# Last projection computed channel-major, g_ffn moved to the gathered slots, and ring loads and a table load reordered, in a hybrid-mixer and expert layer

## The chip, the cores and the metric

The kernel runs on one core of a Trainium2 chip. Five engines work side by side, each with its own instruction stream, and meet on semaphores: TensorE (PE, with its weight loads PEld), VectorE (DVE), ScalarE (ACT), GpSimd (POOL) and SyncE (SP), whose stream here issues the DMAs. The metric is the device time of one execution in microseconds. The kernel before takes 448.52 us (median of three runs, 448.43 to 449.1).

## The reference

One layer over 256 tokens (T) of 1024 channels (D), all in float32:

```python
u = rms_norm(x, g_mix)
z = u @ w_in                                  # 1024 -> 6144: six segments of 1024
h = rg_lru(conv4(u_rnn)); y_a = (h * gelu(u_gelu)) @ w_rnn_out
c = conv31(c_val * sigmoid(c_gate)); y_b = silu(layer_norm(c)) @ w_conf_out
h = x + (sigmoid(z_ga) * y_a + sigmoid(z_gb) * y_b) @ w_out
t = rms_norm(h, g_ffn)                        # router and experts read this
group = argmax(softmax(t @ w_group_router + b)); two of that group's 8 experts by t @ w_expert_router + b
out = h + sum over the two: weight * (silu(t @ w_gate[e]) * (t @ w_up[e])) @ w_down[e]
out = rms_norm(out, g_final)
```

There are 32 experts of width 256; each has three float32 matrices of 1 MiB, so the experts alone are 96 MiB, and the mixer's projections another 36 MiB.

## The kernel before

**Mixer (0 to 225 us).** The 36 panels of 1 MiB (1024 rows by 256 columns: `w_in`, then `w_rnn_out`, `w_conf_out`, `w_out`, four panels each) stream through four slots of the ring. A float32 product is made from three reduced products: each weight and each operand is split into a high part and a low remainder (`split_products`, L1501 to L1503). ScalarE copies the high part of a panel (`weight_hi`, L729); the low part is the difference, taken for some panels by VectorE in one instruction (`weight_lo`, L1004, 128x2048) and for others by GpSimd in two (L678, 128x1024 each). Panels of index `K_WOUT + 2` and `K_WOUT + 3`, the last two of `w_out`, have theirs on GpSimd. The layer norm's mean over channels is a product with a matrix of ones: GpSimd and VectorE first sum eight channel chunks to two (L1130 is the last of these adds, 128x512), and TensorE sums two parts (`channel_sums`, L1563).

**Last projection and routing (200 to 235 us).** The product with `w_out` has tokens on partitions: for each panel p and each half tc of the tokens 24 matmuls of 256 columns. VectorE adds the product to x (L1191, names `hres<-hres,ps`, eight times). ScalarE squares each sum with an accumulator (L894). TensorE transposes h back, 128x128 at a time (`h_transposes`, L1603), ScalarE copies the transposes out of PSUM (L900), and TensorE multiplies them with the 36 router columns `wrt` (`logits`, L1611). Before that VectorE scales `wrt` by g_ffn in eight instructions (L1196, 128x36 each), which stand in its stream behind the fourth add; TensorE waits for them (`dve_gw`) ahead of its first logits, behind the third panel. VectorE also makes hn = h * g_ffn (L1183), ScalarE scales it by the root mean square (L915), and TensorE copies h into four PSUM pairs with an identity (L1645), where the experts' outputs are later summed. Then comes the routing, a chain of small VectorE instructions from L1215 on.

**Experts (235 to 433 us).** Tokens are gathered into slots by products with a selection matrix (L1707), ScalarE copies the slots out of PSUM into `xslot` (L937 128x256, L942 128x512), and gate and up (L1748), then down (L1806) follow for five groups of experts. Which experts come in which order is known only after routing (`dve_order`), except for the first 24 matrices. The expert matrices are 96 units of 1 MiB. The first 22 (`RING`) are loaded as the mixer's buffers die, each to a place of its own. Unit 22 takes the place of unit 0 again, unit 23 that of unit 1, and so on; SP waits for the matmuls that last read a place (`place_free`), and from unit 24 on also for `dve_order`. SP's stream is in order: a load that waits holds all behind it. In the profile such an issue has the engine SPq.

**End (433 to 445 us).** The last down product is scaled by ScalarE in two halves (L969), scattered to tokens, added, normalised and stored. ScalarE's table for the square root is loaded (L692) between the two halves.

The functions and classes of edits that matter below: `weight_lo`, `channel_sums`, `squares`, `take_hT`, `ffn_gain`, `h_transposes`, `logits`, `second_slots`, and SP's `load_unit` and `place_free`.

Of the kernel before, what the change touches and what calls it, by code (L numbers as in the profile page):

```python
# [28 lines left out]
P = 128  # L29
# [70 lines left out]

LAP_END = SPAN_UNITS // RING * RING
# [10 lines left out]

def landed(n):


    return sum(16 * len(unit_places(m)) for m in same_place(n) if m <= n)
# [12 lines left out]
GAIN_PLACE, OUT_PLACE = RING - 2, RING - 1  # L129

# [27 lines left out]
def build(nc, x, g_mix, w_in, rnn_conv_w, rnn_conv_b, lru_w_r, lru_b_r, lru_w_i, lru_b_i, lru_a_param,  # L158
# [23 lines left out]
    with stack:  # L182
# [8 lines left out]
        extra = sb("extra", [P, 2, PANEL])  # L191
        ident = sb("ident", [P, P])
# [16 lines left out]
        ssp = sb("ssp", [P, TC, SEG])  # L209
# [31 lines left out]
        with ExitStack() as alias:  # L241
            gffn = sb("gffn", [P, D], F32, alias)
# [89 lines left out]
        pe_hT = sem("pe_hT")  # L332
        act_hT = sem("act_hT")
        dve_gw = sem("dve_gw")
        pe_logit = sem("pe_logit")
        dve_rstd2 = sem("dve_rstd2")
        dve_hg = sem("dve_hg")
# [20 lines left out]
        pe_gu_half = sem("pe_gu_half")  # L358
        pe_gu = sem("pe_gu")
# [82 lines left out]

        def by_stride(row):
            return row.rearrange("p (k a) -> p a k", k=KC)
# [42 lines left out]
        def _(sp):  # L487
            for tc in range(TC):
                sp.dma_start(hres[:, tc, :], x_v[:, tc, :]).then_inc(x_in[tc], 16)
            def load_unit(n, experts=None):  # L490
# [8 lines left out]
                else:  # L499
                    src = {GATE: w_gate, UP: w_up, DOWN: w_down}[part][0, bass.ds(experts[0], 1), :, :]  # L500
                    sp.dma_start(dst, src.rearrange("a (p k) n -> p (a k n)", p=P)).then_inc(full, 16)
# [22 lines left out]
            for k in range(NMIX):  # L524
# [23 lines left out]
                if k == K_GB:  # L548
# [3 lines left out]
                    sp.dma_start(brt[:, NG:], bcast(b_expert_router, 0, P)).then_inc(router_in, 16)  # L552

# [12 lines left out]
            sp.wait_ge(dve_yb, 1)  # L566
            sp.dma_start(gffn[:, :], bcast(g_ffn, 0, P)).then_inc(gffn_in, 16)
# [120 lines left out]
        def _(act):  # L688
# [25 lines left out]
            def take_conformer(k):  # L714

                if k % 2 and k > 3:
                    act.wait_ge(dve_cmul, k // 2 * 2 - 2)
                for j in range(2):
# [169 lines left out]
            def squares(p):  # L888
                for tc in range(TC):
                    act.wait_ge(dve_h, 2 * p + tc + 1)  # L890
                    n = 2 * p + tc
                    if n >= 3:
                        act.wait_ge(act_ssq, TC + n - 2)
                    act.activation(lnw[:, n % 3, :], hres[:, tc, p * PN:(p + 1) * PN], ACT.Square,  # L894
                                   accum_out=ssp[:, tc, p:p + 1]).then_inc(act_ssq, 1)

            def take_hT(p):
                for c in (2 * p, 2 * p + 1):
                    act.wait_ge(pe_hT, c + 1)
                    act.activation(actT[:, c, :], ps[:, c % 2, 0:T], ACT.Copy).then_inc(act_hT, 1)  # L900

            ready(ACT.Sqrt, 1)
            for p in range(SEG):
                squares(p)
                if p:
                    take_hT(p - 1)
            act.wait_ge(dve_var, 1)
            act.activation(stat[:, 4:6], stat[:, 2:4], ACT.Sqrt).then_inc(act_std, 1)
            take_hT(SEG - 1)
            act.wait_ge(dve_rstd2, 1)  # L910
            act.wait_ge(dve_hg, 2 * SEG)
            for half in range(2):
                cols = slice(half * D // 2, (half + 1) * D // 2)
# [935 lines left out]
```

## Time and profile before

| | before |
|---|---|
| median of three runs | 448.52 us |
| the profiled execution | 446.73 us |
| its span in the trace | 445.0 us |
| mean granted TensorE clock | 0.985 |
| TensorE busy | 420.6 us (95%) |
| VectorE busy | 237.7 us (53%) |
| ScalarE busy | 193.7 us (44%) |
| GpSimd busy | 156.9 us (35%) |
| HBM read | 141.91 MB, 321 GB/s over the span |

The profiled execution is 0.4% shorter than the median of the timed runs. All times below are from the start of its span. The 40 slices of the page, 11.1 us each, show two stages: up to slice 20 the DMA moves 94 to 298 GB/s and TensorE is 88 to 99% busy; from slice 22 on the DMA moves 407 to 427 GB/s and stays there to the end. The busy share of TensorE counts pipelined matmuls and does not tell by itself which of the two sets the pace of a stage; the waits do.

### The profile page before, as it was taken

Reading aid. Unit: us, or ns where it says so; the run is one execution under the profiler, and the core shown is the slowest. Engines: PE = TensorE matmul, PEld = TensorE weight load, DVE = VectorE, ACT = ScalarE, POOL = GpSimd, SP = SyncE. Lnnn points to the kernel's source line nnn. Section 1 sums busy time; section 2 is a strip of 40 time slices with the busy share of each in tenths; the row PEclk is TensorE's granted clock in tenths of the full one; section 3 lists DMA queues with packets and bytes.
Section 4 is the critical chain, followed back from the end, with each engine's and each line's share of the span. In section 5 each row is a group of like instructions: output and inputs, shape, how many; then the busy total and the mean of one; then the engine's idle time right before and its main releaser. Section 6 shows DMA issues by size and latency. Waiting matters only on the chain.

```text
span 445.0 us, 9308 instructions
## 1 busy us (share of the span) xinstructions
PE 420.6 (95%) x3704; PEld 341.3 (77%) x3704; DVE 237.7 (53%) x535; ACT 193.7 (44%) x301; POOL 156.9 (35%) x97
## 2 busy tenths in 40 slices
PE   8999999999999899999999899979879999999993
PEld 8899999998999899999976556624545576576841
DVE  3789999999999976884565321111102112111115
ACT  7774556849986399446253112110202022022004
POOL 4299998894999868006200000000000000000001
PEclk9999999999999999999999999997989999999998
DMA  8996888652765558968998999999999999999972
GB/s 285 298 286 231 292 295 295 214 190 94 191 203 190 177 202 284 339 229 330 422 407 327 426 421 422 418 415 415 418 422 421 422 420 420 422 419 420 414 312 94
DMA packets 58192, 143.53 MB, mean 323 GB/s; under 512 B 4852, under 2 KB 43772, under 8 KB 46888
## 3 DMA queue, kind: packets, MB, share of 16 engines
q1 hardware_dynamic: 58136, 142.96, 84.4%
q8 instruction: 29, 0.48, 0.4%
q14 instruction: 11, 0.09, 0.1%
q10 hardware_dynamic: 16, 0.00, 0.0%
HBM read 141.91 MB, written 1.05 MB: 321 GB/s over the span
## 4 chain that ended last, share of the span: by engine, by line
PE 51%; DVE 31%; DMA 8%; SPq 3%; issue 3%; ACT 2%; POOLq 0%; POOL 0%; DVEq 0%; ACTq 0%
DVE ps L1088 20%; PE ps L1748 12%; PE ps L1707 8%; PE ps L1806 7%; PE ps L1501 5%; PE ps L1502 5%; PE ps L1503 5%; DMA ring<-in_w_up 5%; DMA ring_high<-in_w_down 4%; PE ps L1679 3%; PE ps L1492 2%; SPq L520 1%; DVE ps L1101 1%; SPq L498 1%; DVE ps L1138 1%
## 5 line engine op out<-in xcount | busy, mean ns | idle before, releaser
L678 POOL TENSOR_TENSOR ring_r<-ring,ring_r 128x1024 fp32r<-128x1024 f32 x58 | 148.1, 2587 | 49.6 <-ACT ring_r L729 49.3
L1501 PE MATMUL ps<-u_hi,ring_r 128*128 128x256 f32 x368 | 102.3, 278 | 1.0 <-ACT bufC L817 0.5
L1502 PE MATMUL ps<-u_lo,ring_r 128*128 128x256 f32 x368 | 101.7, 276 | 0.0
L1503 PE MATMUL ps<-u_hi,ring_r 128*128 128x256 f32 x368 | 101.7, 276 | 0.0
L1088 DVE SCALAR_TENSOR_TENSOR ps<-cpad,par,ps 128x256 f32<-128x256 f32 x232 | 92.1, 483 | 1.1 <-ACT ps L762 1.1
L684 POOL TENSOR_TENSOR hres<-xslot,ring 128x512 f32<-128x512 f32 x1 | 1.3, 1265 | 226.7 <-ACT xslot L986 226.7
L1501 PEld LDWEIGHTS ps<-u_hi,ring_r 128*128 128x128 f32 x368 | 69.1, 188 | 1.9 <-ACT bufC L817 0.9
L729 ACT ACTIVATE ring_r<-ring 128x2048 fp32r<-128x2048 f32 x34 | 65.2, 1918 | 10.0 <-DMA ring<-in_w_in 4.9
L1502 PEld LDWEIGHTS ps<-u_lo,ring_r 128*128 128x128 f32 x368 | 69.2, 188 | 0.0
L1503 PEld LDWEIGHTS ps<-u_hi,ring_r 128*128 128x128 f32 x368 | 69.1, 188 | 0.0
L1366 DVE SCALAR_TENSOR_TENSOR y_lo<-ps,wslot,y_hi 128x1024 fp32r<-128x1024 f32 x9 | 11.5, 1283 | 68.5 <-ACT y_hi L928 68.5
L1381 DVE TENSOR_REDUCE wslot<-ps 32x1 f32<-32x2 f32 (+1 forms) x32 | 5.0, 156 | 76.3 <-PE ps L1762 75.6
L1748 PE MATMUL ps<-ring,xslot 128*32 128x256 f32 (+1 forms) x512 | 38.1, 387 | 4.8 <-DMA ring<-in_w_up 4.8
L1707 PEld LDWEIGHTS ps<-sel,hn 128*128 128x128 f32 x320 | 36.9, 192 | 6.8 <-issue 6.3
L1707 PE MATMUL ps<-sel,hn 128*128 128x128 f32 x320 | 40.0, 280 | 0.0
L949 ACT ACTIVATE sgate<-ps 128x256 f32<-128x256 f32 x10 | 3.8, 385 | 81.9 <-PE ps L1748 81.9
L1748 PEld LDWEIGHTS ps<-ring,xslot 128*32 128x32 f32 (+1 forms) x512 | 21.9, 119 | 19.8 <-DMA ring<-in_w_up 5.7
L1806 PE MATMUL ps<-ring,hidT 128*32 128x512 f32 (+1 forms) x176 | 32.9, 597 | 0.0
L1748 PE MATMUL ps<-ring_high,xslot 128*32 128x256 f32 (+1 forms) x320 | 25.1, 380 | 0.0
L1748 PEld LDWEIGHTS ps<-ring_high,xslot 128*32 128x32 f32 (+1 forms) x320 | 14.8, 118 | 10.2 <-issue 1.8
L937 ACT ACTIVATE xslot<-ps 128x256 f32<-128x256 f32 x20 | 7.7, 384 | 28.4 <-PE ps L1707 28.3
L1806 PEld LDWEIGHTS ps<-ring,hidT 128*32 128x32 f32 (+1 forms) x176 | 8.3, 116 | 15.2 <-issue 12.0
(297 smaller groups left out, 767.9 us busy)
## 6 DMA issues: line engine op xcount, KB each, us to landing
ring<-in_w_in SPq DMA_DIRECT2D x22, 1024.0 KB, 5.3
ring<-in_w_gate SPq DMA_DIRECT2D x16, 1024.0 KB, 13.6
ring_high<-in_w_gate SPq DMA_DIRECT2D x16, 1024.0 KB, 24.6
ring<-in_w_up SPq DMA_DIRECT2D x16, 1024.0 KB, 17.5
ring<-in_w_down SPq DMA_DIRECT2D x16, 1024.0 KB, 19.1
extra<-in_w_up SPq DMA_DIRECT2D x8, 1024.0 KB, 25.7
ring<-in_w_down SPq DMA_DIRECT2D x12, 512.0 KB, 15.2
ring<-in_w_rnn_out SPq DMA_DIRECT2D x4, 1024.0 KB, 5.0
```

What stands on the lines that cost most here:

```text
L678: gp.tensor_tensor(ring_r[:, MIX_SLOT + k % SEG, cols], ring[:, MIX_SLOT + k % SEG, cols], ring_r[:, HI_SLOT + k % SEG, cols].bitcast(F32) ...
L729: act.activation(ring_r[:, HI_SLOT + k % SEG, :], ring[:, MIX_SLOT + k % SEG, :], ACT.Copy).then_inc(act_whi, 1)
L1088: v.scalar_tensor_tensor(out=cpad[:, c, CONVW - 1:] if k == CONVW - 1 else conv_acc(i, j), in0=cpad[:, c, k:k + T], scalar=par[:, c, R_CCW ...
L1366: v.scalar_tensor_tensor(out=y_lo[:, :], in0=ps[:, 6:8, :].rearrange("p a b -> p (a b)"), scalar=wslot[:, pair:pair + 1], in1=y_hi[:, :].b ...
L1492: last = pe.matmul(ps[:, m, 0:T], w[:, k, m * P:(m + 1) * P], actT[:, k, :], start=(k == 0), stop=(k == KC - 1))
L1501: pe.matmul(dst, w_hi(k), x_hi(k), start=(k == 0), stop=False)
L1502: pe.matmul(dst, w_hi(k), x_lo(k), start=False, stop=False)
L1503: last = pe.matmul(dst, w_lo(k), x_hi(k), start=False, stop=(k == KC - 1))
L1679: last = pe.matmul(ps[:, 2 * tc + nn, :], selT[:, pair, tc * P:(tc + 1) * P], y[:, nn * 512:(nn + 1) * 512], start=False, stop=stop, skip_ ...
L1707: last = pe.matmul(dst, hn[:, tc, c * P:(c + 1) * P], sel[:, tc, pair * P:(pair + 1) * P].bitcast(F32), start=(tc == 0), stop=(tc == TC - 1))
L1748: last = pe.matmul(ps[width * j:width * (j + 1), 4, part * FE:(part + 1) * FE], xslot[:, k, j * width:(j + 1) * width], w[j][:, k, :], sta ...
L1806: last = pe.matmul(ps[width * j:width * (j + 1), 6 + nn, :], hidT[:, f, width * j:width * (j + 1)], w[j][:, at + nn * 512:at + (nn + 1) * ...
```

## The change

The kernel after keeps the same stages. Its parts are:

- **x transposed.** Four VectorE copies (`keep_raw`, 128x512 each) keep the transposed raw x, which TensorE has made in PSUM anyway, in the memory that held x by tokens (`hres`, now seen as `xT`).
- **Last projection channel-major.** Weights stand still and tokens stream; chunk c of 128 channels is 24 matmuls of 256 columns. The adds to x stay eight. The transposes of h and ScalarE's copies of them go; the logits of chunk c - 2 stand behind chunk c. The squares lose their accumulator: VectorE adds them up (L1209) and TensorE sums over channels with a column of ones.
- **Copies into PSUM.** The identity products are 16 of 128 columns instead of 4 of 512, and turn h back to tokens; ScalarE reads its input for hn from PSUM.
- **g_ffn.** It is no longer in hn: ScalarE's slot copies apply it per channel (`gcol`), 128 columns at a time, so 128x256 becomes two instructions and 128x512 four. The 512 KB broadcast of g_ffn goes, a small load by channels comes.
- **The place of `wrt *= g_ffn`.** The eight instructions now stand behind the first add, and TensorE waits for them behind the third chunk of eight.
- **Mean of the layer norm.** L1130 goes; TensorE sums four parts instead of two.
- **Ring.** Units 12 to 15, 18 to 20 are issued at other points of the mixer (the diff has them), and units 22 and 23 in two halves: the first when half of the first gate product is done (`pe_gate_part`), the second when all of it is.
- **Root's table.** ScalarE loads it ahead of the last two copies.

```diff
@@ SP
+FIRST_AGAIN = (RING, RING + 1)
+def pieces(n):
+    return 2 if n in FIRST_AGAIN else len(unit_places(n))
-                if k in (K_YB - 1, K_YB + 1):
-                    load_unit(2 * LOW + (k - K_YB + 1) // 2)
-                if K_WOUT - 1 <= k <= K_WOUT:
-                    if k == K_WOUT - 1:
-                        sp.wait_ge(pe_sum, 2)
-                    load_unit(2 * LOW + 2 + k - K_WOUT + 1)
+                if k == K_GA:
+                    load_unit(HIGH + 1)
+                if k in (K_YB - 1, K_YB):
+                    load_unit(2 * LOW + k - K_YB + 1)
+                if k == K_YB + 1:
+                    sp.wait_ge(pe_sum, 2)
+                    load_unit(2 * LOW + 2)
+                if k == K_WOUT - 1:
+                    load_unit(2 * LOW + 3)
+                if k == K_WOUT:
+                    sp.wait_ge(dve_ya, 1)
+                    load_unit(GAIN_PLACE)
-            sp.wait_ge(dve_yb, 1)
-            sp.dma_start(gffn[:, :], bcast(g_ffn, 0, P)).then_inc(gffn_in, 16)
-            sp.wait_ge(dve_hg, 2 * SEG)
-            load_unit(GAIN_PLACE)
-            sp.wait_ge(pe_h_in, 1)
-            for n in (HIGH, HIGH + 1):
-                load_unit(n)
-            for n in range(RING, SPAN_UNITS):
+            sp.wait_ge(pe_h_in, 2 * TC)
+            load_unit(HIGH)
+            for piece in range(2):
+                sp.wait_ge((pe_gate_part, pe_gu_half)[piece], (1, 2)[piece])
+                for n in FIRST_AGAIN:
+                    load_piece(n, piece)
+            for n in range(RING + 2, SPAN_UNITS):
@@ ScalarE
+            for c in range(KC):
+                act.wait_ge(dve_h, c + 1)
+                if c >= 3:
+                    act.wait_ge(dve_sq, c - 2)
+                act.activation(lnw[:, 1 + c % 2 if c else 0, :], xT[:, c, :], ACT.Square).then_inc(act_ssq, 1)
...
-                    act.activation(hn[:, tc, cols], hn[:, tc, cols], ACT.Copy, scale=stat[:, 6 + tc:7 + tc]
-                                   ).then_inc(act_scaled, 1)
+                    act.wait_ge(pe_h_in, TC * half + tc + 1)
+                    act.activation(by_stride(hn[:, tc, :])[:, half * P // 2:(half + 1) * P // 2, :],
+                                   ps[:, 2 * tc + half, :].rearrange("p (a k) -> p a k", k=KC), ACT.Copy,
+                                   scale=stat[:, 6 + tc:7 + tc]).then_inc(act_scaled, 1)
+            def slots_in(chunk, gathered):
+                return act.activation(xslot[:, chunk, :], gathered, ACT.Copy, scale=gcol[:, chunk:chunk + 1])
...
+                ready(ACT.Sqrt, 2)
                 act.wait_ge(dve_ws, (r + 1) * NE)
                 for half in range(2):
...
-                    if half == 0:
-                        ready(ACT.Sqrt, 2)
@@ VectorE
+            def keep_raw(b):
+                v.wait_ge(pe_uT, KC // 2)
+                v.wait_ge(act_xg, KC)
+                v.tensor_copy(xT[:, 2 * b:2 * b + 2, :].rearrange("p a b -> p (a b)"), ps[:, 4 + b, :]
+                              ).then_inc(dve_raw, 1)
...
-            v.tensor_tensor(lnw[:, 1:3, :], lnw[:, 1:3, :], cpad[:, 6:8, CONVW - 1:], ALU.add).then_inc(dve_chunks, 1)
...
+            for c in range(KC):
+                if c >= 2:
+                    v.wait_ge(act_ssq, TC + c)
+                    if c > 2:
+                        v.wait_ge(dve_sq, c - 2)
+                    v.tensor_tensor(lnw[:, 0, :], lnw[:, 0, :], lnw[:, 1 + (c - 1) % 2, :], ALU.add).then_inc(dve_sq, 1)
+                v.wait_ge(pe_wout, c + 1)
+                v.tensor_tensor(xT[:, c, :], xT[:, c, :], ps[:, 4 + c % 2, 0:T], ALU.add).then_inc(dve_h, 1)
+                if c == 0:
                     v.wait_ge(router_in, 64)
-                    for c in range(KC):
-                        v.tensor_scalar(wrt[:, c, :], wrt[:, c, :], par[:, c, R_GFFN:R_GFFN + 1], None, ALU.mult
+                    for k in range(KC):
+                        v.tensor_scalar(wrt[:, k, :], wrt[:, k, :], par[:, k, R_GFFN:R_GFFN + 1], None, ALU.mult
                                         ).then_inc(dve_gw, 1)
@@ TensorE
+            for c in range(KC):
+                if c >= 2:
+                    pe.wait_ge(dve_h, c - 1)
...
+                split_products(ps[:, 4 + c % 2, 0:T], lambda i: w_hi[:, i, cols], lambda i: w_lo[:, i, cols],
+                               lambda i: bufA_r[:, i, 0:T], lambda i: gateA_r[:, i, :], before=first_use
+                               ).then_inc(pe_wout, 1)
+                if c == 2:
                     pe.wait_ge(dve_gw, KC)
+                if c >= 2:
+                    logits(c - 2)
+            logits(KC - 2)
+            pe.wait_ge(dve_sq, KC - 2)
+            square_sum(0, True)
+            pe.wait_ge(act_ssq, TC + KC)
+            square_sum(1 + (KC - 1) % 2, False).then_inc(pe_ssq, 1)
+            logits(KC - 1).then_inc(pe_logit, 1)
+                            if u == pair == part == 0 and k == KC // 2 - 1:
+                                last.then_inc(pe_gate_part, 1)
```

The order of the instructions on three engines, where the diff alone does not show it. First VectorE from its last weight remainder (`ring_r<-ring,ring_r`) into the last projection. `hres<-hres,ps` are the adds to x, `wrt<-wrt,par` the eight multiplications of the router's columns. Before:

```order
L1004 TENSOR_TENSOR ring_r<-ring,ring_r 128x2048
L1191 TENSOR_TENSOR hres<-hres,ps 128x256 x4
L1196 TENSOR_SCALAR wrt<-wrt,par 128x36 x8
L1183 TENSOR_TENSOR hn<-hres,gffn 128x32x8 x2
L1191 TENSOR_TENSOR hres<-hres,ps 128x256 x2
```

After:

```order
L1019 TENSOR_TENSOR ring_r<-ring,ring_r 128x2048
L1211 TENSOR_TENSOR hres<-hres,ps 128x256
L1215 TENSOR_SCALAR wrt<-wrt,par 128x36 x8
L1211 TENSOR_TENSOR hres<-hres,ps 128x256
L1209 TENSOR_TENSOR lnw<-lnw 128x256
```

The eight multiplications have moved ahead of three of the adds, and L1183 is gone.

Second TensorE at the end of the projection: `ident,hres` are the transposes before and the copies into PSUM after, `wrt` the logits. Before:

```order
L1503 MATMUL ps<-ring_r,gateA_r 128x256
L1603 MATMUL ps<-ident,hres 128x128 x4
L1611 MATMUL ps<-wrt,actT 128x36 x4
L1603 MATMUL ps<-ident,hres 128x128 x4
L1611 MATMUL ps<-wrt,actT 128x36 x8
L1645 MATMUL ps<-hres,ident 128x512 x4
```

After:

```order
L1518 MATMUL ps<-bufA_r,ring_r 128x256
L1621 MATMUL ps<-wrt,hres 128x36 x4
L1627 MATMUL ps<-ones,lnw 128x1 x4
L1621 MATMUL ps<-wrt,hres 128x36 x2
L1664 MATMUL ps<-ident,hres 128x128 x16
```

Behind the last product stood eight transposes and twelve logits; now six logits and four sums of squares stand there.

Third SP, from the last loads of the mixer to the first whose place depends on the routing (`order_e`). Before:

```order
L501 DMA ring_out<-in_w_down 128x2048
L501 DMA ring_gain<-in_w_down 128x2048
L501 DMA extra<-in_w_up 128x2048 x2
L501 DMA ring<-in_w_down 128x2048 x2
L520 TENSOR_LOAD order_e
```

After:

```order
L513 DMA ring<-in_w_down 128x2048
L513 DMA ring_out<-in_w_down 128x2048
L513 DMA extra<-in_w_up 128x2048
L518 DMA ring<-in_w_down 128x1024 x4
L537 TENSOR_LOAD order_e
```

One load of each of `ring_gain` and `extra` now stands earlier in the stream, and units 22 and 23 are four half loads instead of two whole ones.

## Rows read from the trace of the kernel before

**Rows 1.** One-stretch view around the end of routing: busy time by engine, clock, DMA share, GB/s.

```profile
236.00:241.00 5.00, 5.00 (x65) 3.92 (x67) 3.25 (x16) 3.29 (x6) 0.00 (x0) 1.00 1.00 418
241.00:245.00 4.00, 4.00 (x64) 2.19 (x56) 1.02 (x5) 0.00 (x0) 0.00 (x0) 1.00 0.58 162
```

**Rows 2.** Timeline from 232 to 256: start, duration, engine, line, idle before in brackets.

```profile
238.90 3.66 PE L1748 MATMUL ps<-ring,xslot 128*32 128x256 f32 x64
...
242.62 1.19 SPq L501 DMA_DIRECT2D ring<-in_w_down  x2
...
245.06 3.98 SPq L501 DMA_DIRECT2D ring<-in_w_gate  x4
```

**Rows 3.** The stretch view later in the experts, columns as in the first group.

```profile
320.00:326.00 6.00, 1.36 (x10) 0.38 (x6) 0.00 (x0) 0.00 (x0) 0.00 (x0) 0.99 1.01 418
326.00:330.00 4.00, 3.82 (x22) 2.27 (x24) 0.00 (x0) 0.00 (x0) 0.00 (x0) 0.59 1.01 422
```

**Rows 4.** Timeline of VectorE from 108 to 165.

```profile
137.65 2.83 DVE L1130 TENSOR_TENSOR lnw<-lnw,cpad 128x512 f32<-128x512 f32 x1
...
154.17 2.35 DVE L1149 TENSOR_TENSOR cpad<-cpad,lnw 128x1024 f32<-128x1024 f32 x2
```

**Rows 5.** Timeline of VectorE from 158 to 180.

```profile
163.57 5.10 DVE L1161 TENSOR_TENSOR cpad<-cpad,lnw 128x1024 f32<-128x1024 f32 x2
```

**Rows 6.** Timeline of TensorE from 140 to 160.

```profile
142.78 0.59 PE L1563 MATMUL ps<-lnw,ones 128*128 128x256 f32 x2
```

**Rows 7.** Timeline of TensorE's weight loads from 135 to 162.

```profile
153.18 0.19 PEld L1501 LDWEIGHTS ps<-bufA_r,ring_r 128*128 128x128 f32 x1 [1.54 <-issue]
```

**Rows 8.** Source view of line 1196: durations in ns, least, median, most.

```profile
L1196 DVE TENSOR_SCALAR wrt<-wrt,par x8: 231/234/1664, 212.2 to 214.7; 128x36 f32<-128x36 f32 x8
```

**Rows 9.** Source view of line 678 from 203 to 214.5, columns as before.

```profile
L678 POOL TENSOR_TENSOR ring_r<-ring,ring_r x4: 2393/2406/3038, 203.7 to 211.5; 128x1024 fp32r<-128x1024 f32 x4
```

**Rows 10.** Timeline of VectorE from 198 to 226.

```profile
202.23 2.28 DVE L1004 TENSOR_TENSOR ring_r<-ring,ring_r 128x2048 fp32r<-128x2048 f32 x1
204.44 0.41 DVE L1191 TENSOR_TENSOR hres<-hres,ps 128x256 f32<-128x256 f32 x1
...
209.04 0.42 DVE L1191 TENSOR_TENSOR hres<-hres,ps 128x256 f32<-128x256 f32 x1 [2.42 <-PE ps L1503]
...
225.01 0.42 DVE L1191 TENSOR_TENSOR hres<-hres,ps 128x256 f32<-128x256 f32 x1 [2.42 <-PE ps L1503]
```

**Rows 11.** Timeline of VectorE from 216.5 to 236.

```profile
229.27 0.43 DVE L1215 SCALAR_TENSOR_TENSOR ps<-ps,stat,brt 128x36 f32<-128x36 f32 x2 [1.32 <-PE ps L1611]
```

**Rows 12.** Timeline of TensorE's weight loads from 216.5 to 236.

```profile
217.70 0.46 PEld L1603 LDWEIGHTS ps<-ident,hres 128*128 128x128 f32 x4
218.13 0.97 PEld L1611 LDWEIGHTS ps<-wrt,actT 128*128 128x128 f32 x8
```

**Rows 13.** Timeline of ScalarE from 216.5 to 236.

```profile
228.19 2.55 ACT L915 ACTIVATE hn<-hn,stat 128x512 f32<-128x512 f32 x4
```

**Rows 14.** Waits from 235 to 445: total us, times, longest.

```profile
PEld ps L1806 <- ACT xslot L942: 2.9, 5, 0.6
...
PE ps L1806 <- DMA ring_high<-in_w_down: 0.8, 1, 0.8
```

**Rows 15.** Groups of ScalarE by form: count, busy us, mean ns, idle before.

```profile
L937 ACT ACTIVATE xslot<-ps 128x256 f32<-128x256 f32 x20 | 7.7, 384 | 28.4 <-PE ps L1707 28.3
L942 ACT ACTIVATE xslot<-ps 128x512 f32<-128x512 f32 x10 | 6.0, 598 | 21.2 <-PE ps L1707 21.2
```

**Rows 16.** Timeline of ScalarE from 404 to 445.

```profile
434.24 1.28 ACT L692 ACT_TABLE_LOAD   x1
...
435.64 0.67 ACT L969 ACTIVATE y_hi<-ps,wslot 128x512 fp32r<-128x512 f32 x1
```

**Rows 17.** Timeline of VectorE from 0 to 27.

```profile
15.98 0.53 DVE L1041 COPY par<-ps 128x352 f32<-128x352 f32 x1
...
20.48 0.17 DVE L1055 TENSOR_SCALAR ps<-ps 128x8 f32<-128x8 f32 x1 [2.70 <-ACT ps L783]
```

More of the change, by code:

```diff
@@ L110, in same_place @@
     return [m for m in range(SPAN_UNITS) if place_of(m) == place_of(n)]
+def pieces(n):
+    return 2 if n in FIRST_AGAIN else len(unit_places(n))
 def landed(n):
-    return sum(16 * len(unit_places(m)) for m in same_place(n) if m <= n)
+    return sum(16 * pieces(m) for m in same_place(n) if m <= n)
 def last_in(n):
@@ L1053, in _ @@
                 v.tensor_tensor(cpad[:, c, CONVW - 1:], ps[:, c, 0:T], lnw[:, 0, :], ALU.mult).then_inc(dve_first, 1)
+            for b in range(3):
+                keep_raw(b)
             v.wait_ge(act_lexp, 1)
@@ L1558, in _, with channel_sums @@
                           ).then_inc(pe_lru, 1)
-            def channel_sums(count, bank, parts):
-                pe.wait_ge(dve_chunks, count)
-                pe.matmul(ps[:, bank, 0:T], ones[:, :], parts[:, 0, :], start=True, stop=False)
-                pe.matmul(ps[:, bank, 0:T], ones[:, :], parts[:, 1, :], start=False, stop=True).then_inc(pe_sum, 1)
+            def channel_sums(bank, parts):
+                for i, part in enumerate(parts):
+                    last = pe.matmul(ps[:, bank, 0:T], ones[:, :], part, start=(i == 0), stop=(i == len(parts) - 1))
+                last.then_inc(pe_sum, 1)
             def ga_bank(m):
@@ L1607, in logits, with tokens @@
-            def logits(p):
-                for c in (2 * p, 2 * p + 1):
-                    pe.wait_ge(act_hT, c + 1)
-                    for tc in range(TC):
-                        last = pe.matmul(ps[:, 2 + tc, 0:NG + NE], actT[:, c, tc * P:(tc + 1) * P], wrt[:, c, :],
-                                         start=(c == 0), stop=(c == KC - 1))
-                return last
-            for p in range(SEG):
-                wait_low(K_WOUT + p)
-                w_hi, w_lo = slot_kn(ring_r, HI_SLOT + p), slot_kn(ring_r, MIX_SLOT + p)
+            def tokens(c, tc):
+                return xT[:, c, tc * P:(tc + 1) * P]
@@ L1618, in _, with logits, square_sum @@
+            def logits(c):
+                pe.wait_ge(dve_h, c + 1)
+                for tc in range(TC):
+                    last = pe.matmul(ps[:, 6 + tc, 0:NG + NE], tokens(c, tc), wrt[:, c, :], start=(c == 0), stop=(c == KC - 1),
+                                     skip_group_check=True)
+                return last
+            def square_sum(part, first):
                 for tc in range(TC):
-                    if p:
-                        pe.wait_ge(dve_h, 2 * (p - 1) + tc + 1)
-                    tok = slice(tc * P, (tc + 1) * P)
@@ L1647, in _ @@
-            last.then_inc(pe_h_in, 1)
-            keep_warm(1)
+            for half in range(2):
+                for tc in range(TC):
+                    for j in range(KC // 2):
+                        last = pe.matmul(ps[:, 2 * tc + half, j * P:(j + 1) * P], tokens(KC // 2 * half + j, tc), ident[:, :],
+                                         start=(j == 0), stop=False, skip_group_check=True)
+                    last.then_inc(pe_h_in, 1)
             pe.wait_ge(dve_mask, TC)
```

138 lines of the change are left out of this document (51 added, 87 removed).

## The prediction

> **What bounds the kernel now.** I read the page first, then the stretches, the timelines of single engines where the change cuts in, and the waits of the last stage. Two stages have different limits. Up to 225 us TensorE sets the pace: chunks of the last projection follow each other at 2.42 + 0.42 = 2.84 us, and VectorE waits for each [rows 10]. The reader should see that the 2.42 us in the brackets are released by TensorE, never the other way. After routing the stream of expert matrices sets the pace: where TensorE has nothing, DMA still moves 418 GB/s, as from 320 to 326, when TensorE is busy for 1.36 us of 6 [rows 3]. Between the two lies a hole: from 236 to 241 DMA moves 418 GB/s, from 241 to 245 only 162 [rows 1] (the columns are the stretch, its length, busy time of PE, PEld, DVE, ACT, POOL and SP, the granted clock, the DMA share, GB/s). What was prefetched has landed by then, and SP's next loads are issued at 242.62, when the first gate product, 238.90 to 242.56, has let its place go [rows 2]. So whatever moves the end of that product moves the whole stream behind it, and with it the end.
>
> A third thing matters here: VectorE and GpSimd hinder each other. Two equal pairs of VectorE instructions, 128x1024, take 2.35 us while GpSimd does nothing and 5.10 us while it works [rows 4, 5]. An add of 128x512, for which half of 1.17 would do, took 2.83 [rows 4]. Of the eight small multiplications of `wrt` the first took 1.664 us and the median 0.234 [rows 8]: it began at 212.2, and GpSimd's four instructions of 2.4 us, back to back, were then in their last [rows 9]. Adds that read PSUM took 0.41 to 0.42 in the middle of the same GpSimd work [rows 10].
>
> The Trainium skill (SBUF — State Buffer, section "SBUF: two separate sides") says that the port pair which VectorE and GpSimd share is an exclusive lock, held for a whole instruction by whoever starts first, and that the other blocks entirely; the 1.664 us agree. By it one multiplication at a time would slip in between two GpSimd instructions, and the eight would be done at about 215.0, TensorE's stand below would be 6.0 us and the sum 0.5 us larger; my sum goes by the rows.
>
> **The change part by part**, against the profiled execution of 446.73 us (span 445.0).
>
> 1. *Start.* Four copies of 128x512 from PSUM; the copy of 128x352 took 0.53 [rows 17], so 0.53 x 512/352 = 0.77 each. Three fit into VectorE's idle 2.70 us ahead of 20.48 [rows 17]; the first delays TensorE's parameter transposes a little. 0, bounds 0 to +0.8 (the first one uncovered).
>
> 2. *Mean.* The 2.83 us add [rows 4] goes from VectorE's chain that ends in TensorE's idle 1.54 us from 151.64 to 153.18 [rows 7] (marked "issue", but ahead of a product whose operand VectorE makes). That wait can go and no more: -1.5, bounds 0 and -1.5, I take -1.5 because the add is longer than the wait. TensorE does two more parts; two cost 0.59 pipelined [rows 6], as four passes of 256 columns each perhaps 0.5 apiece: +1.0, bounds 0.6 and 1.2. Together -0.5.
>
> 3. *Logits inside the projection.* Before its end stood eight transposes (twice 0.46) and a group of logits (0.97) [rows 12], 1.9 us. Now ten logits, 20 rows of the trace, stand there: 20 x 0.97/8 = 2.4. +0.5, bounds 0.4 and 0.7.
>
> 4. *`wrt *= g_ffn` behind the first add.* This is the term that decides. The first add ends at 204.86 [rows 10]; GpSimd then has most of its four instructions ahead, which run from 203.7 to 211.5 + 2.4 = 213.9 (203.7 and 211.5 are the first and last start) [rows 9]. They must run: they make the low parts of the last two panels. The multiplications are instructions from SBUF to SBUF, so each waits as L1196's first one did, and the pair of 5.10 says that passing once is not enough: it lost 2.75 us, more than one GpSimd instruction of 2.4 [rows 5, 9]. If one or two pass behind each GpSimd instruction, whose ends are then near 206.8, 209.2, 211.7 and 214.2, the last is done at 214.6. TensorE wants them behind its third chunk, at 209.04 [rows 10]; before, it wanted them only at the first logits, at 218.13 [rows 12], and they were done at 214.7 [rows 8]. Queued behind them on VectorE are the second and third add, which TensorE needs for chunk four (0.42 each, covered by the logits that it does first). So TensorE stands for 214.6 - 209.04 = 5.5 us. Bounds 0 (all eight pass at once) and 6.0.
>
> 5. *The clock behind that stand.* From 320 to 326 TensorE was nearly idle, and the next 4 us had a granted clock of 0.59 while it was busy 3.82 [rows 3]; 4 x (1 - 0.59) = 1.6 us lost. Here I take +1.5, bounds 0 and 2.0.
>
> 6. *Behind the last product.* The add to x that follows it starts at 225.01 [rows 10], and the first routing instruction starts at 229.27 [rows 11]: 4.26 us. Now: add 0.42, square 0.42, the sums of squares and the last logits, about 1.9 in all, and then variance, root, reciprocal and the wait for them, 2.7. That is -1.6. ScalarE's scaling into hn (2.55 before [rows 13]) now waits for the copies into PSUM, and its slot copies are two for one: 0.4 back. -1.2, bounds -0.5 and -2.0.
>
> 7. *Halves of units 22 and 23.* The first halves leave at half of the gate product, 3.66/2 = 1.8 us earlier [rows 2]; they are 1 MiB together, enough until the second halves come, and DMA is idle there [rows 1]. -1.8, bounds 0 (if the loads for which `dve_order` gates SP are what starts the stream, 245.06 [rows 2]) and -1.8. The other loads that move (units 12 to 15, 18 to 20) go to where DMA has room; none was the last to be waited for. 0.
>
> 8. *g_ffn in the slot copies.* 128x256 took 384 ns and 128x512 598 [rows 15]; the 214 ns between them are 256 columns, so a fixed 170 is paid again per extra instruction: 2 x 0.17 + some scale = 0.4 per chain of slots. TensorE's down product already waited 2.9 us in five groups for those copies [rows 14]. Under the stream most of this is hidden. At the end it is not: there TensorE waited only 0.8 for the last unit [rows 14], so about three groups' 0.4 less 0.8 stay: +0.3, bounds 0 and +1.5 (TensorE bound over all of the last stage).
>
> 9. *Root's table.* 1.28 us stood between the two halves of the last copy (434.24, then 435.64) [rows 16]. Ahead of both it lies under the last down product: -1.0, bounds 0 and -1.3.
>
> The sum: -0.5 + 0.5 + 5.5 + 1.5 - 1.2 - 1.8 + 0.3 - 1.0 = +3.3, so 450.0 for the profiled execution. The median of the runs shown is 448.52 - 446.73 = 1.8 above that execution, so 451.8.
>
> **The rivals.**
>
> *A: the multiplications pass GpSimd in one go.* They are eight short instructions with no wait between them. If VectorE keeps the way once it has it, they are done at 206.8 + 1.9 = 208.7, ahead of 209.04, and terms 4 and 5 are nothing: 0.5 - 0.5 - 1.2 - 1.8 + 0.3 - 1.0 = -3.7, or 444.8. For it: seven of eight took 0.23 in a row [rows 8]. Against it: those seven ran when GpSimd had ended [rows 9], and the pair of 5.10 did not pass in one go [rows 5]. It is the case on the faster side, and it decides as soon as the eighth is done by 209.
>
> *B: three pass at a time.* Short instructions are queued closer than the 128x1024 pair, so GpSimd may get its turn later. Three, three and two behind three GpSimd instructions are done at about 212.4: a stand of 3.4 us, with the clock hardly touched (0.3). The sum is 0.0: 448.5, no change.
>
> *C: the stand is there but the gain at the stream is not.* If the restart hangs on `dve_order` rather than on the gate's end, term 7 is nothing: 453.6. For it: the four loads at 245.06 wait for it [rows 2]. Against it: units 22 and 23 don't, and were issued at 242.62.
>
> **How the numbers follow.** The forecast with its own bounds, 449.5 to 453.6, has 0.50; A 0.25; B 0.20; C 0.05. About 0.2%, 0.9 us, is what a measurement of this kernel can tell from no change. A is nearly all faster, B is split round no change with a third on the fast side, the forecast is slower but for a small part: faster 0.32, same 0.12, slower 0.56. Since A and the forecast lie on both sides, the range covers half of A, all of B and nearly all of the forecast: 444.6 to 453.6.
>
> **What would show it.** In the profile after: the eight multiplications should lie between about 205 and 214.6 with several of over 1 us, and TensorE should be idle for some 5 us behind its third chunk, released by VectorE's `wrt`, with a granted clock under 0.8 in the few us behind. The wait of 1.54 near 151 should be gone. The first routing instruction should start 2.7 us behind the last product, the first half load 1.8 us ahead of the end of the gate product, and no table load should stand between the last two copies. If the multiplications are done by 209, A holds and the kernel is faster by some 3.7 us; if TensorE's waits for `xslot` grow by more than 1 us at the end, term 8 is too small; if DMA is not at 418 GB/s some 2 us behind the first half load, term 7 is wrong.

## The result and the profile after

The kernel after takes 454.9 us (median) against 448.43 us before: a ratio of 1.0171, 95% interval 1.013 to 1.0211. The profiled execution takes 453.75 us, its span is 451.1 us; before it was 446.73 and 445.0. So of the 7.0 us in the profiled executions 6.1 lie inside the span and 0.9 outside it. One of the twelve executions of gw_early_wide, below, was in a slower state and is left out of its medians.

The forecast was 451.8 us and a range up to 453.6. The direction and the main mechanism, TensorE standing behind the moved multiplications, were right; two steps of the sum failed, and the size with them: +3.3 us were forecast, some 6.5 were measured.

**The stand of TensorE.** Timeline of VectorE in the kernel after (start, duration, instruction, idle time before in brackets), from its first add to x on; the adds answer to those of [rows 10]:

```profile
203.50 0.41 DVE L1211 TENSOR_TENSOR hres<-hres,ps 128x256 f32<-128x256 f32 x1
203.83 9.59 DVE L1215 TENSOR_SCALAR wrt<-wrt,par 128x36 f32<-128x36 f32 x8
213.34 0.41 DVE L1211 TENSOR_TENSOR hres<-hres,ps 128x256 f32<-128x256 f32 x1
...
232.23 0.42 DVE L1211 TENSOR_TENSOR hres<-hres,ps 128x256 f32<-128x256 f32 x1 [2.00 <-PE ps L1518]
...
234.54 0.43 DVE L1230 SCALAR_TENSOR_TENSOR ps<-ps,stat,brt 128x36 f32<-128x36 f32 x2
```

The eight small multiplications took 9.59 us instead of 2.70. The first line below is theirs in the timeline of the kernel before, the second is that of GpSimd's four instructions in the kernel after:

```profile
212.22 2.70 DVE L1196 TENSOR_SCALAR wrt<-wrt,par 128x36 f32<-128x36 f32 x8
...
202.81 9.98 POOL L701 TENSOR_TENSOR ring_r<-ring,ring_r 128x1024 fp32r<-128x1024 f32 x4 [26.56 <-ACT ring_r L754]
```

The source view of the line of the multiplications in the kernel after, in full and for three stretches, shows how they passed (durations in ns: least, median, most):

```profile
L1215 DVE TENSOR_SCALAR wrt<-wrt,par x8: 229/1140/2437, 203.8 to 213.2; 128x36 f32<-128x36 f32 x8
...
  PE ps L1621: 5.3, 1
...
L1215 DVE TENSOR_SCALAR wrt<-wrt,par x2: 2051/2244/2437, 203.8 to 205.8; 128x36 f32<-128x36 f32 x2
...
L1215 DVE TENSOR_SCALAR wrt<-wrt,par x2: 2378/2408/2437, 205.8 to 208.2; 128x36 f32<-128x36 f32 x2
...
L1215 DVE TENSOR_SCALAR wrt<-wrt,par x5: 229/230/2377, 210.4 to 213.2; 128x36 f32<-128x36 f32 x5
```

Four of them lasted 2.05 to 2.44 us, one for each of GpSimd's four instructions; the other four 0.23, behind the last. (The stretches overlap at their ends.) TensorE waited 5.3 us for them. GpSimd's four took 9.98 us, against 10.10 in the kernel before: the waiting was all on VectorE's side. The Trainium skill (SBUF — State Buffer, section "SBUF: two separate sides") says that the port pair shared by VectorE and GpSimd goes to one side for a whole instruction; this trace agrees, with one multiplication to one GpSimd instruction.

Stretches with the columns of [rows 1] (the clock is the third number from the end), the first of the kernel before, the others of the kernel after:

```profile
213.50:218.00 4.50, 4.50 (x40) 4.50 (x39) 2.68 (x11) 0.51 (x2) 0.35 (x1) 1.00 1.01 419
...
208.00:213.50 5.50, 0.18 (x3) 0.03 (x1) 5.50 (x8) 0.27 (x1) 4.79 (x3) 0.76 1.01 422
213.50:218.00 4.50, 4.50 (x22) 4.50 (x23) 1.42 (x4) 0.83 (x2) 0.00 (x0) 0.53 0.04 16
218.00:224.00 6.00, 6.00 (x53) 6.00 (x53) 1.69 (x4) 0.83 (x2) 0.00 (x0) 1.00 0.66 242
```

TensorE was idle from 208 to 213.5, and the next 4.5 us ran at a granted clock of 0.53, near the lower of its two levels, 1.2 GHz of 2.4: 4.5 x 0.47 = 2.1 us lost, by estimate.

**The restart of the stream.** SP's issues in the kernel after, to be held against 242.62 and 245.06 in [rows 2]:

```profile
246.95 2.56 SPq L518 DMA_DIRECT2D ring<-in_w_down  x4
251.15 3.98 SPq L513 DMA_DIRECT2D ring<-in_w_gate  x4
```

The stretches behind them in the same kernel, with the columns of [rows 1]:

```profile
248.00:250.00 2.00, 2.00 (x24) 1.04 (x20) 0.01 (x1) 0.00 (x0) 0.00 (x0) 1.00 0.85 215
250.00:252.00 2.00, 2.00 (x40) 1.17 (x36) 1.86 (x9) 0.00 (x0) 0.00 (x0) 1.00 1.01 373
252.00:254.00 2.00, 2.00 (x33) 1.24 (x26) 0.90 (x5) 0.38 (x1) 0.00 (x0) 1.00 0.90 270
254.00:256.00 2.00, 1.58 (x16) 1.49 (x14) 0.32 (x3) 0.50 (x2) 0.00 (x0) 1.00 1.05 436
```

The first halves leave 4.33 us later than the whole units did before, the gate product starts 6.0 later (244.90 against 238.90), so the halves do come 1.7 us earlier against the gate. But the next load comes at 251.15, which is 6.25 us behind the start of the gate product, as before (245.06 - 238.90 = 6.16). The halves have run through by 252 to 254 (270 GB/s), and the stream is whole only from 254 on. What that next load waited for stands in SP's own waits, first of the kernel before, then of the kernel after:

```profile
SPq L520 <- DVE order_e L1339: 0.3, 1, 0.3
...
SPq L537 <- DVE order_e L1354: 0.7, 1, 0.7
```

It is the order of the experts, which VectorE writes at 243.91 before and at 249.99 after, 5.0 and 5.1 us behind the start of the gate product; the load follows 1.15 us later in both.

**The end.** TensorE's waits from 235 us to the end (total, times, longest), in the kernel after, which answer to [rows 14]:

```profile
PEld ps L1824 <- ACT xslot L943: 5.7, 5, 1.1
...
PEld ps L1824 <- DMA ring_high<-in_w_down: 0.4, 1, 0.4
```

ScalarE's group of slot copies there (count, busy us, mean ns, idle before), which answers to [rows 15]:

```profile
L943 ACT ACTIVATE xslot<-ps,gcol 128x128 f32<-128x128 f32 x80 | 23.9, 366 | 47.3 <-PE ps L1725 47.3
```

In the kernel before, the weight loads too waited for the last unit:

```profile
PEld ps L1806 <- DMA ring_high<-in_w_down: 1.9, 2, 1.8
```

The wait for slots is 5.7 us instead of 2.9, the wait for the last unit 0.4 instead of 1.9 (weight loads): TensorE sets the end now. Behind the last down product ScalarE's table load is gone from between the copies; it stands at 436.67, the second copy at 440.80 in the timeline of ScalarE, which answers to [rows 16]:

```profile
436.67 1.28 ACT L715 ACT_TABLE_LOAD   x1
...
440.80 0.69 ACT L986 ACTIVATE y_hi<-ps,wslot 128x512 fp32r<-128x512 f32 x1 [0.17 <-PE ps L1824]
```

**Something that no step spoke of.** SP issues its stores 5.24 us later, first before, then after:

```profile
440.45 2.15 SPq L603 DMA_DIRECT2D out<-hres  x4
...
445.69 2.14 SPq L626 DMA_DIRECT2D out<-hres  x4
```

The execution ends 7.0 us later: 6.28 us behind this issue before, 8.06 after. So 1.8 us are lost there. Half of them lie inside the span. The queues of the DMA from 5 us ahead of the end of the span to 5 us behind it, in the kernel after (packets, MB, share):

```profile
q8 instruction: 1, 0.02, 0.7%
q14 instruction: 2, 0.02, 0.5%
```

The kernel before has no instruction packet in that stretch. The q8 packet comes 1.8 us behind the end of the span.

The profiled 7.0 us, put together from the two traces: 0.9 us less up to the third chunk, +5.3 stand, +2.1 slow clock behind it, +0.6 logits, which puts the last add 7.2 us later; -1.95 up to the first routing instruction (2.31 us instead of 4.26), +0.7 given back at ScalarE's scaling and slots, so that the gate product starts 6.0 later; -0.2 at the restart; +1.05 slow clock at 332 to 338 and +1.5 narrow slot copies, against 1.9 of waiting for the last unit that has gone; -1.15 table load; +1.8 behind the issue of the stores. That makes 6.95.

### The profile page after: what moved, and what is told of

Same layout as the page of the kernel before. It is cut to its first block, busy times and chain, and to the rows that moved or that the text cites. A ratio compares the mean times of both kernels' runs of the same rounds, so it can differ in the third digit from the quotient of the medians.

```text
span 451.1 us, 9387 instructions
## 1 busy us (share of the span) xinstructions
PE 421.9 (94%) x3722; PEld 346.2 (77%) x3722; DVE 245.5 (54%) x535; ACT 202.9 (45%) x335; POOL 156.2 (35%) x97
## 3 DMA queue, kind: packets, MB, share of 16 engines
HBM read 141.39 MB, written 1.05 MB: 316 GB/s over the span
## 4 chain that ended last, share of the span: by engine, by line
PE 71%; DVE 9%; DMA 8%; ACT 4%; SPq 4%; issue 2%; POOL 1%; POOLq 0%; ACTq 0%; DVEq 0%
PE ps L1764 14%; PE ps L1516 12%; PE ps L1518 12%; PE ps L1517 12%; PE ps L1725 8%; PE ps L1824 6%; DMA ring<-in_w_up 4%; PE ps L1697 3%; DVE wrt L1215 2%; PE ps L1467 2%; DMA ring<-in_w_in 2%; DMA ring<-in_w_rnn_out 1%; ACT xslot L943 1%; POOL ring_r L701 1%; SPq L537 1%
## 5 line engine op out<-in xcount | busy, mean ns | idle before, releaser
L943 ACT ACTIVATE xslot<-ps,gcol 128x128 f32<-128x128 f32 x80 | 23.9, 366 | 47.3 <-PE ps L1725 47.3
L1764 PE MATMUL ps<-ring,xslot 128*32 128x256 f32 (+1 forms) x512 | 39.3, 392 | 4.8 <-DMA ring<-in_w_up 4.8
L1764 PEld LDWEIGHTS ps<-ring,xslot 128*32 128x32 f32 (+1 forms) x512 | 23.7, 121 | 19.1 <-DMA ring<-in_w_up 5.7
L1516 PE MATMUL ps<-bufA_r,ring_r 128*128 128x256 f32 x128 | 37.5, 293 | 0.0
L1518 PE MATMUL ps<-bufA_r,ring_r 128*128 128x256 f32 x128 | 36.7, 286 | 0.0
```

The costliest lines, as they stand in the source:

```text
L943: return act.activation(xslot[:, chunk, :], gathered, ACT.Copy, scale=gcol[:, chunk:chunk + 1])
L1516: pe.matmul(dst, w_hi(k), x_hi(k), start=(k == 0), stop=False)
L1518: last = pe.matmul(dst, w_lo(k), x_hi(k), start=False, stop=(k == KC - 1))
L1764: last = pe.matmul(ps[width * j:width * (j + 1), 4, part * FE:(part + 1) * FE], xslot[:, k, j * width:(j + 1) * width], w[j][:, k, :], sta ...
```

## The experiments

Each was timed beside the kernel before on the same chip. The time behind the span is the device time less the span: 1.76 us in the median of 29 executions of the kernel before, with one of 3.41; other kernels below spread more.

**The multiplications where GpSimd is idle (gw_early).**

```diff
                 weight_lo(K_YB + 2 + p)
+                if p < SEG - 1:
+                    v.wait_ge(router_in, 64)
+                    for k in range(3 * p, min(3 * p + 3, KC)):
+                        v.tensor_scalar(wrt[:, k, :], wrt[:, k, :], par[:, k, R_GFFN:R_GFFN + 1], None, ALU.mult
+                                        ).then_inc(dve_gw, 1)
...
-                if c == 0:
-                    v.wait_ge(router_in, 64)
...
```

> The kernel after with one edit: the eight multiplications of the router's columns by g_ffn stand where VectorE waits for TensorE's chunks of the projection before (three, three and two behind three weight remainders, 184 to 196 us), while GpSimd has no work. Theory (they wait for GpSimd's instructions, and TensorE for them): TensorE's 5.3 us ahead of the first logits and the slow clock behind it (chunk four took 4.4 instead of 2.84 us) go, the eight take 0.23 us each, and the routing starts 6.9 us earlier; profiled span about 444.5 to 445, device time within 1 us of the kernel before. Rival (TensorE would have waited there in any case, for the low parts of the last two panels that GpSimd makes): the wait turns up at chunk five instead and most of the loss stays, 452 us or more.

Measured: 447.55 us against 447.42, ratio 1.0001 (0.9974 to 1.0029). The whole loss is gone. The source view of the multiplications in this run:

```profile
L1205 DVE TENSOR_SCALAR wrt<-wrt,par x8: 235/238/241, 188.3 to 199.8; 128x36 f32<-128x36 f32 x8
```

Its stretches at the place where the kernel after stood:

```profile
208.00:213.50 5.50, 5.50 (x50) 5.50 (x48) 2.61 (x2) 2.78 (x6) 5.50 (x3) 1.00 1.01 420
213.50:218.00 4.50, 4.50 (x40) 4.50 (x40) 3.23 (x5) 0.84 (x2) 1.46 (x1) 1.00 1.01 391
```

GpSimd works as long as before, TensorE does not stand, and the clock stays at 1.00. No wait turned up at chunk five, so the rival falls. Something else took the place of the multiplications: two of the additions of squares, which read and write SBUF alone, now meet GpSimd and take 2.28 and 1.71 us, where the later ones take 0.42:

```profile
210.43 2.28 DVE L1214 TENSOR_TENSOR lnw<-lnw 128x256 f32<-128x256 f32 x1 [2.79 <-ACT lnw L918]
...
213.52 1.71 DVE L1214 TENSOR_TENSOR lnw<-lnw 128x256 f32<-128x256 f32 x1 [0.48 <-ACT lnw L918]
```

The third add to x waits behind the first of them until 212.63, but TensorE, at work on the chunk before the one that needs it, did not have to wait. The kernel is not faster than before, though, where the rest of my sum came to -3.7.

**The same place in the kernel before (before_gw_first).**

```diff
                     v.tensor_tensor(hcol, hcol, ps[:, 4 + tc, 0:PN], ALU.add).then_inc(dve_h, 1)
+                    if p == tc == 0:
+                        v.wait_ge(router_in, 64)
+                        for c in range(KC):
+                            v.tensor_scalar(wrt[:, c, :], wrt[:, c, :], ...
```

> The kernel before with one edit: its eight multiplications of the router's columns stand behind its first add to x instead of its fourth. Theory: they wait for GpSimd there too, the second add is queued behind them, and TensorE waits for that add ahead of its fourth product: 5.0 to 5.5 us of idle TensorE and 1 to 2 us of slow clock, 5.5 to 7 us slower than the kernel before. Rival (the loss needs the layout of the kernel after, where the logits themselves wait): within 1 us of the kernel before.

Measured: 456.3 us, ratio 1.0184 (1.0145 to 1.0223). One moved loop alone makes the old kernel as slow as the whole change did. The source view of the multiplications in it:

```profile
L1195 DVE TENSOR_SCALAR wrt<-wrt,par x8: 230/1144/2430, 207.1 to 216.4; 128x36 f32<-128x36 f32 x8
```

The longest of TensorE's waits in it:

```profile
PE ps L1502 <- DVE hres L1191: 5.7, 1, 5.7
```

The time behind its span is 1.77 us, as in the kernel before, and the trace has no instruction packet at the end. The loss is larger than I expected, 8.9 us in the medians. The profiled execution is the longest of the six (a span of 458.1 us, 454.55 in the median) and holds more than the stand of 5.7 us and the slow clock behind it (0.69 over 218 to 224, where the kernel before had 1.00): its first add comes 2.3 us later than in the kernel before, and its clock falls a second time, to 0.50 from 239 to 244. Why, was not found.

**The halves undone (gw_early_whole).**

```diff
-FIRST_AGAIN = (RING, RING + 1)
+FIRST_AGAIN = ()
...
-            for piece in range(2):
-                sp.wait_ge((pe_gate_part, pe_gu_half)[piece], (1, 2)[piece])
-                for n in FIRST_AGAIN:
-                    load_piece(n, piece)
-            for n in range(RING + 2, SPAN_UNITS):
+            for n in range(RING, SPAN_UNITS):
```

> The run gw_early with units 22 and 23 loaded whole at the end of the first gate product, as before. My prediction held the halves to be worth 1.8 us: then this run is 1.8 us slower than gw_early. Rival (what starts the stream is the next loads, which wait for the order of the experts, and the halves only cover part of the hole): this run is at most 0.5 us slower, since in the two traces at hand the stream after the change stood 5.8 us later where the gate product was 6.0 us later.

Measured: 447.09 us against 447.55 with halves; the two ratios are 0.9989 (0.9967 to 1.0012) and 1.0001 (0.9974 to 1.0029). The halves are worth nothing that can be measured. What starts the stream is unit 24: it leaves 6.2 us behind the start of the gate product in every trace (6.16 to 6.25), with halves or without. That its wait is the one for the order of the experts stands in SP's waits above. No kernel was run in which that order comes earlier, so what this would bring is open.

**The slot copies as wide as before (gw_early_wide).**

```diff
-                        slots_in(2 * c, first_gather(c)[:, 0:P])
-                        slots_in(2 * c + 1, first_gather(c)[:, P:]).then_inc(act_xslot, 1)
+                        act.activation(xslot[:, 2 * c:2 * c + 2, :].rearrange("p a b -> p (a b)"), first_gather(c),
+                                       ACT.Copy).then_inc(act_xslot, 1)
```

> The run gw_early with the slot copies as wide as before (128x256 and 128x512) and without g_ffn, which is left out of the experts' input here. Theory (from the middle of the experts on TensorE sets the end, and three groups pay 0.45 us each for the narrow copies): 1.0 to 1.5 us faster than gw_early. Rival (hidden under the stream of matrices, as three quarters of my term 8 had it): within 0.4 us of gw_early.

Measured: 447.28 us, within 0.3 of gw_early: by the device time the rival holds. By the span it does not: the median span is 443.2 us against 444.95, 1.75 less, a little more than the theory had. The traces agree. From the start of the 30 gate and up matmuls near 330 us (the row is shown under term 5 below) to the last down product, 102.57 us pass in the kernel before, 103.55 here and 104.23 in gw_early. The row itself, at the clock that it met, took 5.17, 6.16 and 5.35 of these. The rest is 97.40, 97.39 and 98.88: with wide copies as before, with narrow ones 1.5 us more. What hides it in the device time is the time behind the span, 4.45 us in the median (2.01 to 5.18) against 2.69 (and 1.76 before). Beside the copies and the missing g_ffn only the length of ScalarE's code differs.

**The length of the programs (gw_early_pad, wide_whole_pad).**

```diff
             for c in range(KC):
+                if c in (3, 4, 5, 6):
+                    for m in range(6):
+                        at = (c - 3) * 6 + m
+                        act.activation(padt[:, at:at + 1], ones[:, 0:1], ACT.Square)
                 act.wait_ge(dve_h, c + 1)
```

> The run gw_early with 24 tiny ScalarE instructions (one column each) where ScalarE waits for VectorE's adds in the projection. Nothing else in the order changes, and nobody waits for them. It asks what the time behind the span hangs on: 1.76 us in every run of the kernel before, 2.4 to 2.9 in gw_early, 4.5 in most of gw_early_wide, whose ScalarE program is 50 instructions shorter. Theory (it is instruction fetches at the end, whose place follows from the length of the programs): the time behind the span differs from 2.7 by more than 0.3 us, or the number of instruction packets in the last 10 us differs from three. Rival (it belongs to the work of the kernel after, as the later stores): 2.4 to 2.9 as in gw_early, with three packets.

Measured: 449.69 us (ratio 1.0026, 0.9995 to 1.0058), 2.66 us behind the span, as in gw_early, but one instruction packet around the end instead of three; the queues of the DMA from 5 us ahead of the end of this run's span to 5 us behind it:

```profile
q8 instruction: 1, 0.02, 0.6%
```

So padding moves the instruction packets, and behind the span this length of it brings nothing back. By itself it decides little.

> The run gw_early with whole loads of units 22 and 23, wide slot copies without g_ffn (left out of the experts' input), and 8 tiny ScalarE instructions, so that ScalarE's, SP's, VectorE's and GpSimd's programs are as long as in the kernel before and TensorE's one instruction longer. Theory (program lengths decide the fetches at the end): the time behind the span is 1.8 us again, no instruction packets in the last 10 us, and with the span of gw_early_wide (443.4) the device time is 445. Rival (the work decides): 2.7 to 4.5 us behind the span.

Measured: 1.83 us behind the span in the median (1.74 to 2.73), no instruction packet there, and 446.94 us (ratio 0.996, 0.9934 to 0.9986). The span, 445.15, was 1.7 longer than expected; of these 1.1 are in the kernel before too, whose median span is 446.6 beside this run and 445.5 beside gw_early_wide. With program lengths as before, the time at the end is as before, though most of the work of the change is in it (not the halves, the narrow copies and g_ffn). That speaks for the fetches, and against the later stores.

From the issue of the stores to the end of the profiled execution the nine traces fall into line by their instruction packets: 6.28 us in each of the four without any around the end (before, before_gw_first, wide_whole_pad, fixed), 7.15 with one behind the end of the span (gw_early_pad), 7.91 to 8.06 with two more inside the span (after, gw_early, gw_early_whole), 9.02 with all three behind it (gw_early_wide). So the padding of gw_early_pad did bring back some 0.8 us, inside the span. That the packets cause the time is not shown, and which engine's fetch the end would wait for was not found.

**A kernel that beats both (fixed).** The second function stands in VectorE's loop over the groups and replaces that of ScalarE; the halves are undone as above.

```diff
             weight_hi(K_WOUT + 2)
+            act.wait_ge(router_in, 64)
+            for k in range(KC):
+                act.activation(wrt[:, k, :], wrt[:, k, :], ACT.Copy, scale=par[:, k, R_GFFN:R_GFFN + 1]
+                               ).then_inc(dve_gw, 1)
             weight_hi(K_WOUT + 3)
...
+                    def second_slots(half):
+                        v.wait_ge(pe_gather, g * GATHERS + (KC // 2 + 1 + half))
+                        at = slice(KC // 2 * half, KC // 2 * (half + 1))
+                        v.tensor_tensor(xslot[:, at, :], ps[:, 7, :].rearrange("p (a b) -> p a b", b=P),
+                                        bcast(gcol[:, at].rearrange("p (a b) -> p a b", b=1), 2, P), ALU.mult
+                                        ).then_inc(act_xslot, 1)
```

> The kernel after with three edits. The multiplications of the router's columns by g_ffn are made by ScalarE, ahead of its last weight copy, where it waits 1.8 us for a panel; units 22 and 23 are loaded whole at the end of the first gate product; the second half of each group's slots is copied out of PSUM by VectorE, 128x512 in one instruction with g_ffn broadcast over the columns, and only the first half by ScalarE in pieces of 128. Theory: the stand goes, halves cost nothing, TensorE waits less for slots at the end; the span is some 1.5 to 2 us under that of the kernel before, 443.5, and the device time 445 to 446, faster by 0.3 to 0.6%. Rival (the time behind the end of the span, 2.7 us in gw_early against 1.76 before, stays or grows): no faster than the kernel before.

Measured: 445.34 us against 448.37, ratio 0.9918 (0.9887 to 0.9949), 2.08 us behind the span (1.74 to 2.97): 0.8% less than the kernel before, and the interval leaves out no change. The three edits were not timed one by one. The timeline of ScalarE in it, at the moved multiplications:

```profile
204.20 1.81 ACT L908 ACTIVATE wrt<-wrt,par 128x36 f32<-128x36 f32 x8
206.24 1.92 ACT L750 ACTIVATE ring_r<-ring 128x2048 fp32r<-128x2048 f32 x1 [0.22 <-DMA ring<-in_w_out]
```

TensorE's wait for slots from 235 us to the end of it:

```profile
PEld ps L1820 <- DVE xslot L1378: 3.4, 5, 0.7
```

The multiplications fill the hole in which ScalarE waits for a panel (1.80 us in the kernel after, 0.22 left), GpSimd's work does not touch them, and TensorE's wait for slots falls from 5.7 us to 3.4, near the 2.9 of [rows 14].

## Why the prediction missed

Two steps failed: term 7, the gain from the halves, 1.8 us forecast and 0.2 measured, and the end of the execution behind the issue of the stores, which the sum took for constant and which grew by 1.8 us, half of it outside the span. Term 5, the clock, was too small by 0.6. The first and the last of these the experiments and traces explain; why the end grew stays open.

- **Term 4, the stand:** 5.3 us for 5.5 forecast. Of the two rivals neither came: VectorE neither kept the way (A) nor passed three at a time (B). It passed one at a time, which my bound of 6.0 stood for.
- **Term 5, the clock:** right in kind, too small: 2.1 us, where I took 1.5 of 0 to 2.0. A second piece was left out: after the wait for a unit at 329 to 332 the clock was 0.57 over 332 to 338, where the kernel before, after the same wait, had 0.59 for 4 us [rows 3] and was back sooner. The gate-and-up row took 6.22 us there against 5.17: +1.05 (below: the row before, the row after, and the stretch after). The row differs as much between kernels that have the change (5.34 in fixed, 6.61 in gw_early_whole), so I take it for spread; with one trace for each kernel that is not shown.

```profile
326.18 5.17 PE L1748 MATMUL ps<-ring,xslot 128*64 128x256 f32 x30 [1.84 <-DMA ring<-in_w_up]
...
331.95 6.22 PE L1764 MATMUL ps<-ring,xslot 128*64 128x256 f32 x30 [1.83 <-DMA ring<-in_w_up]
...
332.00:338.00 6.00, 6.00 (x30) 3.28 (x30) 0.00 (x0) 0.00 (x0) 0.00 (x0) 0.57 1.01 422
```

- **Terms 2, 3 and 6:** -0.9 for -0.5, +0.55 for +0.5, and -1.2 for -1.2, of which -1.95 and +0.7. The wait of 1.54 [rows 7] is gone from the trace of the kernel after, as forecast. But in the six experiments built on that kernel the first add came 1.0 to 5.4 us later than in it, for a reason that I did not find; so the -0.9 holds for this trace only.
- **Term 7, the halves, is a step that failed:** -0.2 for -1.8; undoing them costs nothing (gw_early_whole), and unit 24, not the halves, starts the stream. I had named the case as rival C and gave it 1 in 20. I took the 1 MiB of the first halves for cover enough, and did not add up that all halves together, 5 us of transfer, end before the load that waits 6.2 us behind the start of the gate product has landed.
- **Term 8, the slot copies:** +1.5 at the end for a gross 1.2, and the slack against it was 1.9, not 0.8. The row that I read, 0.8 for matmuls [rows 14], leaves out the weight loads, which waited 1.9 in the same place.
- **Term 9, the table:** -1.15 for -1.0.
- **Left out altogether, the other step that failed:** 1.8 us behind the issue of the stores. I had divided the execution into its span and a rest of 1.73 us and took the rest for constant. It is not: 2.65 us in the kernel after, and 0.9 more were lost inside the span. The Trainium skill (Runtime: NRT & Kernel Launch, section "Instruction fetch mechanics") says that a taken branch to a target that is not among the pages at hand makes the engine fetch it before it goes on; the packets at the end and the two padded runs would fit that, but no run here shows a branch there, and the cause stays open.

The profile is 3.7 us above the forecast's 3.3. Of these 1.6 are term 7, 1.8 the end of the program, 0.6 the clock behind the stand and 0.3 the last stage (1.05 + 1.5 - 1.9 against the 0.3 of term 8); terms 2, 4 and 9 gave back 0.4, 0.2 and 0.15; that makes 3.55. Without the stand the change is worth nothing by the device time (gw_early): by the profile its gains (0.9 at the mean, 1.2 at routing, 1.15 at the end) went to logits, narrow copies and the time behind the stores.

Still open: two of the five timed executions of the kernel after have a span of 456.3 us, the others 451.1 to 452.3; the kernel before spreads from 444.7 to 449.2. Neither the trace of after nor the runs say where the longer ones lose it.

## What to carry to other kernels

Before a small VectorE instruction from SBUF to SBUF is moved, look at what GpSimd does at its new place: each such instruction may cost a whole GpSimd instruction. Here it was free of that on ScalarE, and on VectorE where GpSimd was idle. Where a load is let go earlier, look at when the load after it can leave, since that one sets the stream. And compare the time outside the span of two kernels: here it moved by 0.9 to 2.7 us, though the stores that end the kernels are the same.

## What the runs showed of the hardware beyond the forecast

One of these VectorE instructions, from SBUF to SBUF, passed per GpSimd instruction, though it is short: four times 2.05 to 2.44 us for 0.23 us of work in the kernel after, and up to 2.43 in before_gw_first. Adds that read PSUM went on at 0.41 to 0.42 us beside the same GpSimd work. In the nine profiled executions instruction packets around the end went with 2.6 to 4.45 us behind the span, none with 1.7 to 1.8.
